# A hybrid decoder layer on eight cores: two branch units multiplied in float32 instead of in three rounded products

**Profile.** The page is one execution under the profiler, slowest core; times in us unless marked ns, Lnnn a source line. Parts: engine busy times, 40 slices in busy tenths (PEclk is TensorE's granted clock), DMA queues, the critical chain, the costliest instruction groups (busy, mean ns, idle before and its releaser), DMA issues.

```text
span 340.2 us, 4473 instructions; the slowest of 8 cores (337.6 to 340.2 us)
## 1 busy us (share of the span) xinstructions
PE 320.3 (94%) x1645; PEld 217.7 (64%) x1645; DVE 249.0 (73%) x351; ACT 208.9 (61%) x263; POOL 17.6 (5%) x22
## 2 busy tenths in 40 slices
PE   8999999999999989889889999887999999999991
PEld 8888866887887756556556666444555445555760
DVE  1585789579545956889688887999569757575983
ACT  4683859666424476656656766556359766476674
POOL 1006000000000000000600000000220000000000
PEclk9999999999999979999979999997999999999998
DMA  7999998033125998659985577806699999999501
GB/s 176 226 339 298 360 337 295 25 123 123 41 84 217 318 329 249 232 175 313 321 320 182 210 266 307 281 26 246 245 310 330 343 341 336 354 352 339 172 0 31
DMA packets 13168, 81.41 MB, mean 239 GB/s; under 512 B 1564, under 2 KB 2012, under 8 KB 4315
## 3 DMA queue, kind: packets, MB, share of 16 engines
q1 hardware_dynamic: 13147, 81.13, 71.2%
HBM read 80.86 MB, written 0.26 MB: 238 GB/s over the span
## 4 chain that ended last, share of the span: by engine, by line
PE 66%; DVE 20%; issue 7%; ACT 4%; POOL 2%; DVEq 0%; ACTq 0%; POOLq 0%
PE acc L744 7%; PE acc L746 7%; PE acc L745 7%; PE acc L916 6%; PE out L916 4%; DVE w_lo L1352 3%; DVE lo_h L1352 3%; PE out L782 3%; PE out L1079 2%; DVE p_f L1515 2%; PE turn L956 2%; PE score L935 2%; ACT w_hi L1120 2%; PE score L932 2%; PE acc L753 1%
## 5 line engine op out<-in xcount | busy, mean ns | idle before, releaser
L1352 DVE TENSOR_TENSOR w_lo<-raw,w_hi 128x2048 fp32r<-128x2048 f32 (+1 forms) x33 | 68.9, 2093 | 17.6 <-ACT w_hi L1120 16.5
L1120 ACT ACTIVATE w_hi<-raw 128x2048 fp32r<-128x2048 f32 (+1 forms) x33 | 57.7, 1756 | 20.9 <-PE acc L746 9.9
L1248 ACT ACTIVATE p_f<-p_f,top 68x512 f32<-68x512 f32 x24 | 17.4, 724 | 24.9 <-DVE top L1518 24.6
L744 PE MATMUL acc<-w_hi,hw_hi 128*68 128x512 f32 x68 | 27.5, 404 | 0.0
L745 PE MATMUL acc<-w_hi,hw_lo 128*68 128x512 f32 x68 | 27.4, 403 | 0.0
L746 PE MATMUL acc<-w_lo,hw_hi 128*68 128x512 f32 x56 | 22.7, 406 | 0.0
L1352 DVE TENSOR_TENSOR lo_more<-raw_more,w_hi 128x2048 fp32r<-128x2048 f32 x8 | 18.3, 2289 | 5.9 <-ACT w_hi L1120 5.4
L1352 DVE TENSOR_TENSOR w_lo<-raw,hi_x 128x2048 fp32r<-128x2048 f32 x7 | 16.0, 2285 | 1.8 <-ACT hi_x L1120 1.6
L1120 ACT ACTIVATE hi_x<-raw 128x2048 fp32r<-128x2048 f32 x7 | 13.4, 1910 | 6.2 <-PE acc L746 4.0
L935 PE MATMUL score<-w_hi,a_t 128*128 128x512 f32 x40 | 16.4, 409 | 0.0
L1120 ACT ACTIVATE w_hi<-raw_more 128x2048 fp32r<-128x2048 f32 x8 | 15.3, 1910 | 1.7 <-PE acc L746 1.7
(11 more groups left out here) (370 smaller groups left out, 789.9 us busy)
## 6 DMA issues: line engine op xcount, KB each, us to landing
raw<-units SPq DMA_DIRECT2D x38, 1024.0 KB, 10.8
raw_more<-units SPq DMA_DIRECT2D x15, 1024.0 KB, 11.6
raw_h<-units SPq DMA_DIRECT2D x8, 1024.0 KB, 13.0
raw_x<-units SPq DMA_DIRECT2D x6, 1024.0 KB, 12.5
raw<-units SPq DMA_DIRECT2D x6, 512.0 KB, 13.0
raw_last<-units SPq DMA_DIRECT2D x2, 1024.0 KB, 11.6
x_t<-xt SPq DMA_DIRECT2D x3, 580.0 KB, 13.6
w_sb<-w SPq DMA_DIRECT2D x2, 512.0 KB
```

Source lines behind the costliest of these rows:

```text
L744: pe.matmul(to, hi, whi, start=first, stop=False)
L1120: return act.activation(dst, src, ACT.Copy, **kw)
L1248: act.activation(p, p, ACT.Exp, scale=slope(i), bias=top[:, i:i + 1], accum_out=sums[:, i:i + 1]).then_inc(exp_done, 1)
L1352: dve.tensor_tensor(lo_of(n)[:, part], raw_of(n)[:, part], hi_of(n)[:, part].bitcast(F), ALU.subtract).then_inc(w_lo_done, 1)
```

**Starting point.**

- median of 3 runs: 342.63 us (342.38 to 343.14)
- the profiled execution: 341.98 us
- its span on the slowest core (core 5): 340.2 us; the eight cores 337.6 to 340.2
- TensorE busy: 320.3 us (94%), 1645 matmuls
- VectorE busy: 249.0 us (73%), 351 instructions
- ScalarE busy: 208.9 us (61%), 263 instructions
- GpSimd busy: 17.6 us (5%)
- transfers: 81.41 MB, 239 GB/s on average
- float32 subtraction of a unit (line 1352, the group of 33): 2093 ns each on average
- rounding of a unit (line 1120, the group of 33): 1756 ns each on average

**Reference program.**

```python
# one layer; x: (1, 512, 1024), all float32
h = rmsnorm(x, norm_mix_g)
z = h @ w_in + b_in                     # gates ga, gb, gc and the inputs of three mixers
y_a = fox_attention(fq, fk, fv, ff) @ w_br_a                   # 512 x 512 @ 512 x 1024
y_b = (cb * causal_dwconv(cc * cx, sc_conv_w)) @ w_br_b
y_c = nsa_attention(nq, nkc, nvc, nks, nvs, nkw, nvw, ng, ...) @ w_br_c
mix = sigmoid(ga) * y_a + sigmoid(gb) * y_b + sigmoid(gc) * y_c
x = x + mix @ w_o
u, v = split(rmsnorm(x, norm_ffn_g) @ w_up)
x = x + (silu(causal_dwconv(u, ffn_conv_w)) * v) @ w_down
return rmsnorm(x, norm_final_g)
```

**Change tried.** br(2,0) and br(2,1) join the whole units: TensorE multiplies the raw weights with `y_no`, the turned rows of the sparse attention in float32, in four matmuls a unit. ScalarE no longer rounds these two units and copies the turned rows once, into `y_no`, and frees the bank; VectorE no longer computes the residuals of the two units nor `y_lo` of these rows. `y_hi` and `y_lo` lose a third of their size, and `y_no` and `y_room` keep the layout of the memory. The rounded slots are given in another rotation from here on, since two units take none.

```diff
 def is_whole(n):
-    return UNITS[n][0] == "up" and UNITS[n][1] == "u"
+    return UNITS[n][0:2] in (("up", "u"), ("br", 2))
...
-        y_hi = sb("y_hi", [P, 3, BR_W // P, ROWS], R)
-        y_lo = sb("y_lo", [P, 3, BR_W // P, ROWS], R)
+        y_hi = sb("y_hi", [P, 2, BR_W // P, ROWS], R)
+        y_lo = sb("y_lo", [P, 2, BR_W // P, ROWS], R)
+        y_no = sb("y_no", [P, BR_W // P, ROWS])
+        y_room = sb("y_room", [P, 4 * ROWS])
...
                 elif u[0] in ("win", "br", "wo"):
-                    hi, lo = parts(CH)
+                    if is_whole(n):
+                        whole = raw_of(n)[:, :].rearrange("p (k m) -> p k m", m=CH)
+                    else:
+                        hi, lo = parts(CH)
...
-                    if u[0] == "br":
-                        pe.wait_ge(y_lo_done, Y_ORDER.index(("fo", "cb", "no")[u[1]]) + 1)
+                    if is_whole(n):
+                        pe.wait_ge(y_no_done, 1)
+                    elif u[0] == "br":
+                        pe.wait_ge(y_lo_done, Y_ORDER.index(("fo", "cb")[u[1]]) + 1)
...
                     for k in range(4):
                         kk = 4 * half + k
+                        if is_whole(n):
+                            op = pe.matmul(b[0:ROWS, :], y_no[:, k, :], whole[:, k, :], start=k == 0, stop=k == 3)
+                            continue
...
-                    elif w in ("fo", "no"):
+                    elif w == "fo":
                         act.wait_ge(t_done, T_ORD[step] + 1)
-                        copy(y_hi[:, Y_JOB[w], :, :], turned(b)).then_inc(y_hi_done, 1)
+                        copy(y_hi[:, 0, :, :], turned(b)).then_inc(y_hi_done, 1)
+                    elif w == "no":
+                        act.wait_ge(t_done, T_ORD[step] + 1)
+                        copy(y_no[:, :, :], turned(b)).then_inc(t_free[which], 1)
+                        act.wait_ge(t_free[which], uses + 1)
+                        act.sem_inc(y_no_done, 1)
...
-                    elif w in ("fo", "no"):
-                        j = Y_JOB[w]
+                    elif w == "fo":
                         dve.wait_ge(y_hi_done, Y_ORDER.index(w) + 1)
-                        lows(y_lo[:, j, :, :], turned(b), y_hi[:, j, :, :], y_lo_done)
+                        lows(y_lo[:, 0, :, :], turned(b), y_hi[:, 0, :, :], y_lo_done)
```

More of the change, by code:

```diff
@@ L543, in build_program @@
         cb_done, cc_done, cp_done, conv_t_done, conv_done = (sem(n) for n in ("cb_done", "cc_done", "cp_done", "conv_t_done", "conv_done"))
+        y_no_done = sem("y_no_done")
         o_done, y_f_done, y_hi_done, y_lo_done = (sem(n) for n in ("o_done", "y_f_done", "y_hi_done", "y_lo_done"))
@@ L612, in build_program @@
         KV_NO = {name: i for i, name in enumerate(KV_TILES)}
-        Y_JOB = {"cb": 1, "fo": 0, "no": 2}
         def kv_bank(name):
@@ L1724, in _ @@
                     dve.tensor_scalar(y_out[:, halves_c[0]], y_out[:, halves_c[0]], st2[0:OWN, 3:4], None, ALU.mult).then_inc(y_ready[0], 1)
-Y_ORDER = [s[1] for s in SCHED if s[0] == "turn" and s[1] in ("fo", "cb", "no")]
+Y_ORDER = [s[1] for s in SCHED if s[0] == "turn" and s[1] in ("fo", "cb")]
 def by_hh(w):
```

**Predicted.** TensorE and VectorE were taken to alternate in being late in the merge, with VectorE's queue the chain. Core 5 loses 2.84 and 1.7 us, core 3 becomes slowest at 336.2; 342.63 - 4.0 = 338.6 us, range 337.6 to 340.4.

**Effect.** The edit saved 1.3% of the run time.

The changed kernel takes **337.97 us** (median of 4, 337.75 to 338.11) against 342.50 us (median of 4, 342.19 to 343.14): ratio 0.9866, 95% interval 0.9851 to 0.9881. It is faster, by 4.5 us or 1.3%. The profiled execution took 338.07 us (338.0 was forecast for it, 338.6 for the median); its slowest core is core 4. In most executions of the experiments some cores had a lower mean granted clock (mostly 0.87 to 0.91), so the experiments are read by the undisturbed cores (a mean of 0.975 or more), and runs 1 to 4, which have hardly any, by cores 4 to 7, whose clock was 1.00 through the merge.

What follows compares the result with a forecast made beforehand.

Steps and rivals of the forecast that it cites:

- VectorE's queue is the chain: In the merge of the branches, VectorE's residuals delay the products of br(2,0) and br(2,1); TensorE waits 1.40 and 1.71 us.
- the walk: Step-by-step timing of the merge on the slowest core, from br(0,0) to the second turn at 230.83, before 233.67.
- A float32 unit takes 3.44 us: Each of br(2,0) and br(2,1) on TensorE takes 3.44 us instead of 2.78, +0.66 a unit.
- the wait of 1.40: TensorE's wait for VectorE ahead of the mix's first turn, 1.40 us, was to go, that half being ready at 223.10.
- The second turn: Transposes of the mix's second half start at 230.83, 0.13 us behind what TensorE could do, where it waited 1.71.
- The gain of 2.84 us is carried to the end: The second turn comes 2.84 us earlier, and behind it TensorE needs no one, so the gain stays.
- The clock fall goes with the idle time: Behind the second turn, TensorE's lower clock at 234 to 238 us on core 5 was to go, worth 1.72 us.
- The slowest core: Core 5 comes to 335.7 us and core 3 to a span of 336.2, so core 3 becomes the slowest.
- the transfers: Rival: in the MLP, loads bound the time and br(2,1) frees its slot only about 1.1 us earlier: 341.5 us; chance 0.06.
- the dear float32 unit: Rival: each float32 unit costs 4.74 us, gain to the second turn 0.4, time 342.2 us; chance 0.05.
- the waits that stay: Rival: br(2,x) products are late for another reason, TensorE keeps 1.40 and 1.71 and adds 1.3: 343.9 us; chance 0.05.
- the clock fall that stays: Rival: the clock falls all the same on the slowest core, here or elsewhere: 339.8 us; chance 0.22.

Runs made afterwards that it cites:

- runs 1 to 4: Changed kernel with 12 rounded matmuls a unit for float32, or VectorE's weight operations put back (both units with or without ScalarE's roundings, or br(2,0) alone): stretches 16.17 to 19.00 us.
- run 2: Changed kernel with VectorE operations of the residuals' size and ScalarE's roundings for both units put back: stretch (NSA turn to second mix turn) 19.00 us; one undisturbed execution 339.84 us.
- run 1: Changed kernel with 12 rounded matmuls a unit instead of the float32 ones, no residuals: NSA turn to second mix turn 16.17 to 16.20 us; time estimated 337.3 us.
- kernels 5 and 6: Kernel before with TensorE's idle filled by extra matmuls (undisturbed cores' mean span 338.22 us); changed kernel with 1.77 us wait put back by VectorE operations (338.02 us).
- the last runs: Changed kernel with one or three VectorE residuals moved earlier, timed beside the changed kernel and kernel before: medians 351.94, 352.06, 352.96, 355.96 us, with disturbed cores.
- run 6: Changed kernel with three more VectorE operations ahead of br(2,1)'s product, so TensorE waits 1.77 us before the second turn: ratio 1.0018, from disturbed executions.
- run 4: Changed kernel with VectorE's operation over the weights of br(2,0) alone put back: NSA turn to second mix turn 17.15 us, 0.32 above the changed kernel.
- Runs 2 and 3: Changed kernel with VectorE's operations over both units' weights put back, with and without ScalarE's roundings: NSA turn to second mix turn 18.99 to 19.00 and 18.98 to 19.00 us.

**Why the prediction was right, and where it missed.**

The mechanism came out as it was told, on every core; one step missed, that from the profiled execution to the median (9).

1. **VectorE's queue is the chain.** Right, and shown by runs 1 to 4: with its two operations back the stretch is back but for `y_lo`, and run 2 with the float32 matmuls and VectorE's old queue lies 2.16 us above the changed kernel. That VectorE "is never idle there" is not exact: rows 3 have 0.24 us of idle behind `mix_lo`, which the walk took along in its intervals.
2. **br(2,0) starts at once.** Right: 0.24 us behind the last matmul, where it was 1.05.
3. **A float32 unit takes 3.44 us.** Right: br(2,0) and br(0,1) together take 6.20 us in the trace (6.22 in the walk), and run 1 gives the difference alone, 0.65 (0.66). The Trainium skill's figure of four passes ("FP8 and Floating Point Precision", TensorE Precision Notes) made an estimate of 3.71 a unit; the runs stay at 3.43, 2.78 + 0.65.
4. **The product of br(2,0) is taken 3.65 us behind the start of the unit, and the wait of 1.40 goes.** Measured 3.63 (222.19 less 218.56); the wait is gone.
5. **The second turn, 12.83 us behind the possible start of br(2,0).** Measured 12.82; TensorE could have been there 0.17 earlier (0.13).
6. **The gain of 2.84 us is carried to the end.** 2.87, and 97.7 to 97.8 us behind the turn of `x` on every core of both kernels. No transfer took any of it.
7. **The clock fall goes with the idle time.** Right, for the reason given: kernels 5 and 6. Its price was 1.6 us, where the window gave 1.72; the distance between two instructions is the direct reading.
8. **The slowest core.** Its span was forecast as 336.2 and is 336.3. It is core 4 and not core 3: the cores come to the merge at other times in each execution (the turn of the NSA rows at 212.4 to 214.5 us, before at 212.9 to 214.4). That the last to come was within 0.15 us in both (214.39 and 214.54) is luck, and so is a part of the agreement to 0.1 us.
9. **The median: here the working missed.** The step is the last of the sum: "the median of the runs shown, 342.63, lies 0.65 above it, and by the same difference it becomes 338.6". The offset was not the same: the median after is 0.1 *below* its profiled execution. 338.0 and not 338.6 would have been right, and the time lies just inside the forecast's own range (337.9 to 339.3). By the medians the gain is 4.5 us, the full 2.87 + 1.6; the walk gave 4.0, as it let core 3, which had no fall behind the second turn, take over from core 5. What is behind the offset is not shown, as the unprofiled executions have no trace. It is not simply the clock fall: the profiled execution has a core with both falls already (core 5: 0.86 in 116 to 128 us and 0.86 in 230 to 242). In the executions of the kernel before beside the last runs, the 17 cores with a mean clock of 0.979 to 0.981, as this core has, have spans of 339.8 to 340.9 us (mean 340.25), and the 13 with 0.990 to 0.992, as cores without a fall have, a mean of 337.67. So the more of the eight cores have both falls, the more likely one of them comes out near the upper end; that this made the offset, and that it went with the fall, is argued.

Of the rivals, the transfers, the dear float32 unit and the waits that stay are excluded by the trace and by runs 1 to 4; the clock fall that stays is excluded for this change, and run 6 shows that it would have been right with 1.7 us of idle.

**What to carry to other kernels.**

- Where two engines take turns at being late, what an operation costs is read from what stands between two meetings of the engines: of two equal residuals, one put back cost 0.3 us and both 2.16, so of the two taken away the first was worth 1.84 and the second 0.3. Look for holes of the engine (2.03 and 0.87 us here) and for results that are ready before they are needed (1.66 us), and move work there by changing the order only: that gave another 1.06 us.
- An operation that makes an idle TensorE busier can be dearer by its own time and still pay: 1.3 us of matmuls bought the removal of 2.28 + 2.28 + 0.43 us from the queue that TensorE waited for.
- For a clock fall read the distance between the same two instructions on all cores, not the means of one core; and compare the kernels by these distances where the executions as a whole are disturbed.

**What the runs showed of the chip that was not expected.**

- Behind the same idle time (1.72 us before, 1.77 in kernel 6) some cores fall to the lower clock and some do not, 7 of 16, with 1.6 us as the price each time; behind waits of 1.06 us or less, none of 80. What decides between such cores stays open.
- A second wait ahead of the float32 unit, already fulfilled (VectorE's operation ended at 217.75, the unit began at 218.60 in run 4), went with 0.28 us more between the last matmul and the unit (0.52 against 0.24). Runs 2 and 3 have it too (0.50 and 0.52). Ahead of the second float32 unit, behind a turn, the same wait cost 0.05 us or less (0.30 against 0.25). Its cause stays open.
- From a float32 unit's start to the next unit's first matmul it is 3.03 us (218.56 to 221.59), and the rest of its 3.44 shows as a longer distance (0.63 in place of 0.23 us) between the first two matmuls of that next unit.
